# A feed-forward stage: the down projection of 15 pairs as seven products, with raw weight loads, and the last outputs in halves on VectorE

## The diff under test

- Pairs 1 to 7 of group 1 and 1 to 8 of group 2 compute the down projection as seven products of 4 tiles x 3 matmuls, 84 matmuls for a pair in place of 96, two tiles after each of the 14 products of two units. The four operand sums of the hidden values (t1 to t4) are VectorE's, those of the weights GpSimd's. The products are summed over the pairs in the free `E` buffers and in `y`, and put together once for a group by eight adds (`mix`).
- `o_parts` is gone. In groups 1 and 2 the raw weights of a pair (1 MB in place of 2 MB) are loaded early and split anew by ScalarE and GpSimd.
- At the end VectorE does the outputs of both halves, each in two pieces with a store of its own; the sum over features of the last half is done by TensorE from the squares (8 matmuls), and the tree of the other half is moved between the last adds into `y`.

```diff
+SEVEN = {1: range(1, 8), 2: range(1, 9)}
...
+        t = u % FT
+        if t >= 2 and seven(u - u % 2 - 2):
+            return [2] * NPR
...
+            if seven(u - 2):
+                pair = [("p", u - 2, i, m) for i in range(NPR) for m in range(4)]
...
+        for i, at in enumerate((-3, -1, 1, 2, 4, 6, 6) if seven(d) else (-4, -3, -2, 0)):
+            part_at.setdefault(divmod(e + at, NPR), []).append((d, i, Q + i))
...
+            def load_raw_o(d):
...
+                sp.dma_start(graw[1].rearrange("p (t k) f -> p t k f", t=2),
+                             io["w_ffn"][d % FT:d % FT + 2, :, 2 * KT:3 * KT, :].rearrange("t p k f -> p t k f")
+                             ).then_inc(g_in[1], 16)
...
             for n in range(2):
-                store_y(NGR - 1, n)
+                for k in (0, 4):
+                    wait_ep(sp, NGR - 1, f"out{n}_{k}")
+                    sp.dma_start(io["yT"][:, k:k + 4, tokens(NGR - 1, n)], E[n][:, k:k + 4, 0:W]).then_inc(y_out, 16)
...
+            def low_part(d, i, Q):
+                wait_hi(pool, "q", Q)
+                to = o_part(Q)
+                pool.tensor_tensor(to[:, 1], part_of(d, i), to[:, 0].bitcast(F32), ALU.subtract).then_inc(S["lo"], 1)
...
+                for j in range(NPR):
+                    low_w(pool, NPR * u + 5 + j)
+                    low_parts(u, j)
...
-            output(NGR - 1, 0)
...
+                elif x[0] == "p":
+                    _, d, i, m = x
+                    W, Q = HW[group(d)], first_part[d] + i
+                    hi, lo = f_part(d, F_OF[i])
+                    f_ready(pe, d, F_OF[i])
+                    wait_lo(pe, "q", Q)
+                    w = o_part(Q)
+                    pe.matmul(Y[q % YB][:, 0:W], w[:, 0, m, :], hi[:, 0:W], start=True, stop=False)
+                    pe.matmul(Y[q % YB][:, 0:W], w[:, 0, m, :], lo[:, 0:W], start=False, stop=False)
+                    mm = pe.matmul(Y[q % YB][:, 0:W], w[:, 1, m, :], hi[:, 0:W], start=False, stop=True)
...
+                    if (G, n) == (NGR - 1, 1):
+                        for k in range(KT):
+                            wait_end(pe, G, f"sq1_{k // 4 * 4}")
+                            mm = pe.matmul(Y[q % YB][:, 0:W], mods["ones"][:], E[1][:, k, 0:W], start=k == 0, stop=k == KT - 1)
...
+            def high_parts(u, j):
+                for d, i, Q in part_at.get((u, j), ()):
+                    wait_raw_o(act, d)
+                    if seven(d) and i in (1, 2, 3, 5):
+                        wait_o_sum(act, d, {1: "s1", 2: "s2", 3: "s3", 5: "s4"}[i])
+                    wait_tile(act, part_end[Q - 4] if Q >= 4 else done[FT - 2])
+                    act.activation(o_part(Q)[:, 0], part_of(d, i), ACT.Copy).then_inc(S["hi"], 1)
...
             def collect(u, j):
+                mix(u, j)
...
+                    dve.tensor_tensor(total(x), total(x), Y[q % YB][:, 0:W], ALU.add).then_inc(S["yadd"], 1)
+                    if order[q] == ("y", FT * NGR - 2, 1, 4):
+                        tree(NGR - 1, 0)
...
+                if two is not None:
+                    for name in ("t2", "t4", "t3"):
+                        sum_f(two, name)
...
             collect(NU4, 0)
-            tree(NGR - 1, 0)
-            tree(NGR - 1, 1)
             for n in range(2):
                 inverse(NGR - 1, n)
+                if n:
+                    gate_samples(NGR - 1, n)
                 scale(NGR - 1, n)
-            output(NGR - 1, 1)
+                output(NGR - 1, n)
```

More of the change, by code:

```diff
@@ L1952 @@
 A11, A12, A21, A22 = (slice(4 * i, 4 * i + 4) for i in range(4))
+R11, R21, R12, R22 = (slice(4 * i, 4 * i + 4) for i in range(4))
+SEVEN = {1: range(1, 8), 2: range(1, 9)}
 EARLY = ROWS.index((FB[0] + 2 * HW[0] - 1) // P) + 1
@@ L1961, in group, with seven @@
         return u // FT
+    def seven(d):
+        return d >= FT and d % FT // 2 in SEVEN[group(d)]
     def pieces(u):
-        if u % FT == 2 and u > FT:
+        t = u % FT
+        if t >= 2 and seven(u - u % 2 - 2):
+            return [2] * NPR
+        if t == 2 and u > FT:
             return [0, 0, 0, 0, 2, 3, 3]
-        if u % FT == 3 and u > FT:
+        if t == 3 and u > FT:
             return [3, 3, 2, 0, 0, 0, 0]
@@ L1972, in ffn @@
         if u % 2 == 0 and u:
-            pair = [("y", u - 2, n, m) for n in range(2) for m in range(KT)]
+            if seven(u - 2):
+                pair = [("p", u - 2, i, m) for i in range(NPR) for m in range(4)]
+            else:
+                pair = [("y", u - 2, n, m) for n in range(2) for m in range(KT)]
         for j, tiles in enumerate(pieces(u) if u < NU4 else [2 * KT]):
@@ L1983, in ffn, with copied, f_events @@
         order.append(("sum", NGR - 1, n))
-    added = [sum(x[0] == "y" for x in order[:q + 1]) for q in range(len(order))]
-    done = {}
+    added = [sum(x[0] != "sum" for x in order[:q + 1]) for q in range(len(order))]
+    adds = [q for q, x in enumerate(order) if x[0] != "sum"]
+    def copied(q):
+        x = order[q]
+        return x[1] % FT == 0 or (x[0] == "p" and x[1] % FT == 2 and x[2] < 4)
+    turned = {q for p, q in zip(adds, adds[1:]) if copied(p) != copied(q)}
+    F_OF = [(0, 0), (0, 1), "t2", "t3", (1, 0), (1, 1), "t4"]
+    first_part, parts = {}, 0
+    for d in range(FT, NU4, 2):
+        first_part[d] = parts
+        parts += NPR if seven(d) else 4
+    done, part_end = {}, {}
     for q, x in enumerate(order):
         if x[0] == "y":
-            for d in (x[1], x[1] + 1):
-                done[d], done[d, x[2]] = q + 1, q + 1
+            _, d, n, m = x
+            done[d, n] = done[d + 1, n] = done[d, (0, n)] = done[d, (1, n)] = done[d] = done[d + 1] = q + 1
+            if d >= FT:
+                for k in range(2):
+                    part_end[first_part[d] + 2 * (m // 4) + k] = q + 1
+        if x[0] == "p":
+            done[x[1]] = q + 1
+            done[x[1], F_OF[x[2]]] = part_end[first_part[x[1]] + x[2]] = q + 1
+    sevens = [d for d in range(0, NU4, 2) if seven(d)]
+    x_before = dict(zip(sevens[1:], sevens))
+    part_at, raw_at = {}, {}
+    for d, Q in first_part.items():
+        e = NPR * (d + 2)
+        raw_at[d if d % FT == 0 else d + 1] = d
+        for i, at in enumerate((-3, -1, 1, 2, 4, 6, 6) if seven(d) else (-4, -3, -2, 0)):
+            part_at.setdefault(divmod(e + at, NPR), []).append((d, i, Q + i))
+    def f_events(u):
+        names = [("f", 0), ("lo", 0), ("f", 1)]
+        if not seven(u - u % 2):
+            return names + [("lo", 1)]
+        return names + (["t2", "t4", "t3", "lot2", "lot3", ("lo", 1), "lot4"] if u % 2 else ["t1", "lot1"])
+    f_at, count = {}, 0
+    for u in range(NU4):
+        for name in f_events(u):
+            count += 1
+            f_at[u, name] = count
+        f_at[u, "last"] = count
+    mix_at = {}
+    for G, r in SEVEN.items():
+        e = NPR * (FT * G + 2 * r[-1] + 2)
+        for i in range(8):
+            mix_at.setdefault(divmod(e + (8, 9, 11, 13, 14, 15, 16, 17)[i], NPR), []).append((G, i))
     with ExitStack() as ctx:
@@ L2033, in ffn @@
         SPLIT["o", FT - 1] = len(SPLIT) + 1
-        STORE = {x: k for k, x in enumerate(SPLIT)}
+        for Q in range(parts):
+            SPLIT["q", Q] = len(SPLIT) + 1
         S_ADD = {"s3": 1, "s1": 2, "s2": 3, "s4": 4}
         COMB = {"c11": 1, "u2": 2, "t": 3, "c22": 4, "u4": 5, "c21": 6, "c12": 7}
-        FV = {("f", 0): 1, ("lo", 0): 2, ("f", 1): 3, ("lo", 1): 4}
         UNIT = {("silu", 1): 1, ("p1", 0): 2, ("fhi", 1): 3, ("silu", 0): 4, ("fhi", 0): 5}
@@ L2066, in wait_f, with wait_x, cg, f_part @@
         def wait_f(e, u, kind, n):
-            e.wait_ge(S["f"], 4 * u + FV[kind, n])
+            e.wait_ge(S["f"], f_at[u, (kind, n)])
+        def wait_x(e, u, name):
+            e.wait_ge(S["f"], f_at[u, name])
+        def cg(u, n):
+            return (mods["cg_odd"] if u > FT and u % 2 else cg_even)[n]
+        def f_part(d, key):
+            if key in ("t2", "t3", "t4"):
+                i = ("t2", "t3", "t4").index(key)
+                return [b[:, i, :] for b in mods["x_parts"]]
+            return [b[key[0]][:, key[1], :] for b in (f_hi, f_lo)]
+        def f_ready(e, d, key):
+            if key == (0, 1) and seven(d):
+                wait_x(e, d, "lot1")
+            elif key in ("t2", "t3", "t4"):
+                wait_x(e, d + 1, "lo" + key)
+            else:
+                wait_f(e, d + key[0], "lo", key[1])
+        def o_part(Q):
+            return o[Q % 4 // 2][:, :, 4 * (Q % 2):4 * (Q % 2) + 4, :]
+        def sums_of(d, i):
+            return (E[0][:, 0:4], E[0][:, 4:8], E[1][:, 0:4], E[1][:, 4:8],
+                    y[:, 0:4, 0], y[:, 0:4, 1], y[:, 4:8, 0])[i]
+        def total(x):
+            W = HW[group(x[1])]
+            return y[:, x[3], x[2], 0:W] if x[0] == "y" else sums_of(x[1], x[2])[:, x[3], 0:W]
+        def part_of(d, i):
+            if not seven(d):
+                return graw[1][:, (R11, R12, R21, R22)[i], :]
```

(154 more changed lines are left out.)

147 lines of the change are left out of this document (75 added, 72 removed).

## The program it belongs to

```python
h = _rmsnorm(x, g_pre_ffn) * (1.0 + sc_f) + sh_f
gate, up = jnp.split(jnp.einsum('btd,df->btf', h, w_ffn_in), 2, axis=-1)
f = jnp.einsum('btf,fd->btd', jax.nn.silu(gate) * up, w_ffn_out)
x = x + gt_f * _rmsnorm(f, g_post_ffn)
```

## Baseline

| what | before |
|---|---|
| median of 3 runs | 2789.65 us (2785.44 to 2795.16) |
| the profiled execution | 2790.03 us, span 2788.1 us |
| TensorE matmul busy | 2552.7 us, 92% of the span |
| VectorE / ScalarE / GpSimd busy | 1742.2 / 1095.0 / 896.4 us |
| mean granted TensorE clock | 0.966 of full speed |
| last add into `y` in the last group, its end | 2757.0 us from the span's start |
| last reciprocal of the last group, VectorE | 2768.16 us, 2.28 us long |

### One profiled run, no edit

How to read it: one execution, slowest core, us unless ns; L and a number is a source line. 1 busy time by engine, 2 the same in 40 slices (tenths; PEclk the granted TensorE clock), 3 DMA queues, 4 the chain that set the end, 5 groups by cost and what they waited for, 6 DMA issues and landing times.

```text
span 2788.1 us, 42200 instructions
## 1 busy us (share of the span) xinstructions
PE 2552.7 (92%) x15508; PEld 2388.6 (86%) x15508; DVE 1742.2 (62%) x2474; ACT 1095.0 (39%) x1921; POOL 896.4 (32%) x740
## 2 busy tenths in 40 slices
PE   5999999868888969997899999899999999999995
PEld 4999999747777757775899999899999999999995
DVE  3798779566776746745577777754444465444446
ACT  3545545357767764554433333340101124011012
POOL 2566567322323211001565565311212212122121
PEclk8999999979999989998999999999999999999998
DMA  7345345253333326965798787687657659576574
GB/s 259 113 159 188 121 157 182 74 124 86 93 94 97 99 70 195 276 202 147 282 345 309 290 323 288 234 269 261 236 195 249 241 175 300 200 253 236 195 249 134
DMA packets 262598, 557.60 MB, mean 200 GB/s; under 512 B 25266, under 2 KB 163506, under 8 KB 250626
## 3 DMA queue, kind: packets, MB, share of 16 engines
q1 hardware_dynamic: 189906, 331.19, 36.1%
q0 software_dynamic: 50688, 207.64, 21.6%
q10 hardware_dynamic: 21808, 16.09, 2.1%
HBM read 404.70 MB, written 150.18 MB: 199 GB/s over the span
## 4 chain that ended last, share of the span: by engine, by line
PE 40%; issue 4%; DVE 3%; DMA 3%; POOL 1%; ACT 1%; SPq 0%; DVEq 0%; ACTq 0%; POOLq 0%
PE p_z L2353 24%; PE p_y L2375 16%; DMA w_parts<-p_c 1%; DMA p_c<-w_parts 1%; DMA o_parts<-p_o 1%; POOL p_o L2298 1%; POOL p_c L2147 0%; DVE p_T_lo L2226 0%; DVE p_tt L2548 0%; DVE p_y L2597 0%; DVE ffn_wraw L2196 0%; DVE p_rstd L2590 0%; ACT p_o L2400 0%; DVE p_E L2219 0%; DVE p_E L2579 0%
## 5 line engine op out<-in xcount | busy, mean ns | idle before, releaser
L2353 PE MATMUL p_z<-p_T_hi,p_c 128*128 128x342 f32 (+1 forms) x3696 | 915.1, 323 | 20.3 <-PEq L1317 8.2
L2353 PEld LDWEIGHTS p_z<-p_T_hi,p_c 128*128 128x128 f32 x3696 | 655.6, 191 | 25.2 <-issue 15.6
L2353 PE MATMUL p_z<-p_T_lo,p_c 128*128 128x342 f32 (+1 forms) x1848 | 596.4, 323 | 0.0
L2375 PE MATMUL p_y<-p_f_hi,p_o 128*128 128x342 f32 (+1 forms) x2112 | 534.3, 323 | 20.6 <-POOL p_o L2298 7.4
L2375 PEld LDWEIGHTS p_y<-p_f_hi,p_o 128*128 128x128 f32 x2112 | 375.8, 191 | 25.3 <-issue 10.6
L2574 DVE TENSOR_TENSOR p_y<-p_y 128x342 f32<-128x342 f32 (+1 forms) x480 | 239.1, 509 | 198.7 <-PE p_y L2375 198.6
L359 POOL TENSOR_TENSOR p_w_lo<-p_wraw,p_w_hi 128x1024 fp32r<-128x1024 f32 x100 | 294.0, 2949 | 205.2 <-ACT p_w_hi L434 204.9
L2147 POOL DMA_DIRECT2D p_c<-w_parts x308 | 163.0, 530 | 607.2 <-PE p_z L2353 604.7
L2353 PEld LDWEIGHTS p_z<-p_T_lo,p_c 128*128 128x128 f32 x1848 | 352.2, 191 | 0.5 <-issue 0.2
L2375 PE MATMUL p_y<-p_f_lo,p_o 128*128 128x342 f32 (+1 forms) x1056 | 341.0, 323 | 0.0
L394 PE MATMUL p_proj<-p_h_hi,p_w_hi 128*128 128x412 f32 (+1 forms) x800 | 285.5, 357 | 8.8 <-DVE p_h_lo L612 8.7
(11 more groups left out here) (302 smaller groups left out, 4214.1 us busy)
## 6 DMA issues: line engine op xcount, KB each, us to landing
p_c<-w_parts POOLq DMA_DIRECT2D x308, 512.0 KB, 5.7
w_parts<-p_c SPq DMA_DIRECT2D x154, 512.0 KB, 4.3
p_wraw<-w_in SPq DMA_DIRECT2D x100, 512.0 KB, 4.8
p_o<-o_parts POOLq DMA_DIRECT2D x44, 1024.0 KB, 6.8
o_parts<-p_o SPq DMA_DIRECT2D x22, 1024.0 KB, 4.9
p_ada<-w_ada SPq DMA_DIRECT2D x32, 512.0 KB, 4.4
sq_group<-z SPq DMA_DIRECT2D x110, 128.0 KB, 3.2
p_graw<-w_ffn SPq DMA_DIRECT2D x11, 1024.0 KB, 7.0
```

What stands on the lines that cost most here:

```text
L2353: mm = pe.matmul(out[:, 0:W], c[r][:, a, k, :], b[j][:, k, 0:W], start=i == 0, stop=i == 11)
L2375: mm = pe.matmul(Y[q % YB][:, 0:W], o[s][:, a, m, :], b[s][:, n, 0:W], start=s == 0 and i == 0, stop=s == 1 and i == 2)
```

## Timing with the edit

The edit saved 1.1% of the run time.

The changed kernel took 2763.73 us (median of 4 runs, 2758.83 to 2766.69) beside 2792.09 us for the kernel before: ratio 0.9894, 95% interval 0.9877 to 0.9912. Timed once more it took 2755.16 us beside 2790.0 us: 0.9879, interval 0.9857 to 0.9901. The profiled execution was one of 2758.83 us with a span of 2757.0 us, against a span of 2788.1 us before: 31.1 us to be found in the two traces.

A forecast was written before the change was run, and what follows sets the result against it. The prediction took the stage to be bound by TensorE. From 2789.65 us it took off 28.4 us for matmuls and 6 us at the end and added 3 us given back: about 2758 us, between 2746 and 2775 us.

The forecast's parts named there:

- 28.4 us for 180 matmuls at 157.6 ns: In the 15 changed pairs, dropping 12 matmuls each saves 28.4 us if nothing new stops TensorE.
- VectorE's room: In a changed pair, 12 adds of 510 ns, four sums and three low parts bring VectorE from 45% to about 70%.
- 3 us given back in the changed pairs and at the turns: Some 1% of the 600 us of changed pairs and two group turns may be lost, judged from group 0; put at 3 us.
- 6 us at the end: After the last matmuls, a first scaling some 3 us earlier and a last store of half the bytes save about 6 us.
- The way to a slower time, GpSimd's splits delaying its loads: In the 15 pairs, gate and up loads come late; TensorE waits over 2.5 us each; about 2800 us at 3; slower: 0.05.

## Looking back

### Why the prediction was right, and where its sums were off

The main cause of the measured outcome is the number of matmuls: 180 fewer in stretches where TensorE never waits. Twelve matmuls added to each of the 15 pairs of the changed kernel brought it from 2763.7 us (2755.2 us when timed once more) to 2788.6 us beside 2792.4 us before, and a pair of units from 39.58 to 41.42 us. The rest is the new end, 5.6 us in the trace; what lighter loads gained and what the turns of the groups lost, some 7 us each, cancel. A total of 2758 us was predicted, within 2746 to 2775 us; the two medians, 2763.7 and 2755.2 us, lie on either side of it.

- **28.4 us for 180 matmuls at 157.6 ns.** Right in kind and a little small. A pair of units went from 41.65 to 39.58 us, 2.07 us instead of 1.89, so 15 pairs gave 31 us. The adds that put the seven sums together, once in each of two groups, took 0.7 us each back. Why the matmuls that are left run at 157.1 ns instead of 157.8 isn't known.
- **VectorE's room.** Predicted to go from 45% to about 70%, measured 193 of 280 us, 69%, with TensorE busy for 280.00 of 280 us. An add beside the pairs took 509 ns, as before.
- **3 us given back in the changed pairs and at the turns.** This step failed, and its small sum came out near the mark by luck, as two larger terms behind it cancel. The 1% behind it doesn't follow from the row that it leaned on: in group 0 TensorE was idle for 10 of 320 us, 3%. The changed pairs gave back nothing but the 1.4 us of the adds. The turns of the groups gave back 7 us in this trace: 2.9 us up to unit 4 of group 1, which other profiles of the same code put as low as 0.2 us, and 4.3 us on the way to unit 4 of group 2, which they put as high as 7.3 us. Against it stood a gain that the prediction didn't see. The kernel before lost 6.1 us in the first of these pairs of group 1, 3.1 us in a wait for weight parts and the rest at the lower clock behind it, when three kinds of loads came together, and 1.3 us in the first one of group 2. The raw loads, half as large, removed both, also with the seven products taken out and group 2's input loaded as early as before. On balance about 1 us was given back in these two traces.
- **6 us at the end.** Measured 5.6 us in the trace (31.7 to 26.0 us). With the old end put back the kernel took 8.9 us more on the same chip, where the two traces put 6.6 us on the end; in a first pair of medians, from different chips, it had taken 2.2 us less, as its trace was 4.3 us ahead when the end began. The second scaling fell from 7.01 to 3.08 us once GpSimd no longer worked beside it; VectorE's added output of 3.08 us and a wait of 1.57 us for the residual, which the prediction didn't have, used this up. The earlier first scaling (3.8 us) and the smaller last store (2.5 us) made the cut.
- **The way to a slower time, GpSimd's splits delaying its loads.** It didn't come: TensorE shows no wait for a load of weight parts in the whole stage, which cost it 4.2 us before.

What stays open in part is the turn into group 2. With the seven products taken out and the raw loads kept, it still took 118.5 us from unit 21 of group 1 to unit 4 of group 2, where the kernel before took 111.5 and the changed one 115.7 or 118.5 us, so the loss is there without the seven products. The waits of TensorE there in the changed kernel (who waited for whom, total, times, longest, 2237 to 2360 us) are spread over several partners:

```profile
PE p_y L2488 <- ACT p_y L2565: 3.0, 1, 3.0
PE p_y L2488 <- DVE p_y L2794: 2.8, 1, 2.8
PE p_y L2488 <- DVE p_f_lo L2778: 2.7, 1, 2.7
PE p_y L2510 <- DVE p_ssum L2807: 1.9, 1, 1.9
PE p_z L2463 <- DVE p_pu L2730: 1.6, 1, 1.6
PE p_z L2463 <- DVE p_T_lo L2317: 1.3, 1, 1.3
```

They are short waits for VectorE and ScalarE, at a place where both also turn the group's operands. In the first unit of the turn, 25.8 us long where it took 23.1 us before, the timelines of GpSimd and VectorE (start, length, instruction) show a delay of VectorE:

```profile
2251.17 2.21 POOL L2403 TENSOR_TENSOR p_o<-p_graw,p_o 128x512 fp32r<-128x512 f32 x1
2252.14 2.68 DVE L2303 TENSOR_TENSOR p_E<-p_E 128x1368 f32<-128x1368 f32 x1
2259.54 1.93 POOL L2403 TENSOR_TENSOR p_o<-p_graw,p_o 128x512 fp32r<-128x512 f32 x1 [5.64 <-ACT p_o L2536]
2260.26 2.65 DVE L2310 TENSOR_TENSOR p_E<-p_E 128x1368 f32<-128x1368 f32 x1
```

Two of VectorE's operand sums start while GpSimd splits raw weights and take 2.68 and 2.65 us. Before, where GpSimd only issued loads in this unit, they took 1.57 and 1.58 us; with the seven products taken out and the raw loads kept, 2.67 and 2.65 us. In the unit just ahead of unit 4, 19.5 us long against 17.2 us before and 17.9 us without the seven products, a low part of VectorE took 3.29 us instead of 0.51 beside a split and a weight sum of GpSimd, and the 1.6 us wait for p_pu stands behind it. That these delays make up the loss is read from the traces; no run takes GpSimd's work away from there, and the rest of the loss stays unexplained. The prediction had the price of GpSimd's work beside VectorE in the scaling at the end, 7.01 us against 3.08, and gave it no term of its own for the new splits.

### What to carry to other kernels

Where TensorE has no idle time over hundreds of us, a scheme with fewer matmuls pays by their number, even if it adds half as much again to VectorE's work, as long as the sums have a place between the products. Price such a change by the length of a repeated unit in the trace. Look for the places where that unit is longer than its neighbours, the turns of groups and the first unit after a large load: there the smaller gains and losses hide. Where a change gives GpSimd more work, look which of VectorE's instructions will start beside it.

### What the runs showed of the hardware

A VectorE instruction that reads two operands from SBUF takes longer here when it starts during a GpSimd instruction that does arithmetic, and one that reads PSUM doesn't. In the changed pairs, VectorE's groups of instructions (count, busy us, mean ns, idle before) between 2397 and 2595 us hold these:

```profile
L2794 DVE TENSOR_TENSOR p_y<-p_y 128x342 f32<-128x342 f32 x60 | 28.9, 509 | 15.7 <-PE p_y L2499 15.7
...
L2736 DVE TENSOR_TENSOR p_cg<-p_cg,p_up 128x342 f32<-128x342 f32 x5 | 6.1, 1217 | 0.0
```

The add from PSUM takes 509 ns, and 29 sums with one operand from PSUM that started during a GpSimd instruction took 0.50 to 0.51 us. The product of two SBUF tiles, 513 ns in the kernel before, takes 1217 ns in the mean. All five of these start while GpSimd splits weights, 1.29 us for a split: four took 0.98 us and one, which met two splits in a row, 2.17 us, and each ended 0.4 us after GpSimd's instruction. The scaling at the end took 7.01 to 7.62 us beside GpSimd's output and 3.08 us alone. The Trainium skill ("SBUF — State Buffer", "SBUF: two separate sides") has VectorE and GpSimd share a pair of ports that one of them holds for a whole instruction, where VectorE has two inputs in SBUF and GpSimd reads SBUF, so that the later one waits for the end of the earlier. These lengths agree with it.

Runs also differ where nothing was changed: in seven profiles the first product of the feed-forward stage was copied between 1324.1 and 1335.0 us, after code that is the same in all. The stretch from unit 21 of group 1 to unit 4 of group 2 took 115.7, 115.7, 118.5 and 118.8 us in four profiles of the same code, at a granted clock of 0.97 in the first two and 0.94 in the others. A term of 5 us is better read from a stretch of the trace without waits than from medians of four runs.
